# Gated delta rule, prompt: where in VectorE's order the value rows are scaled

### Which function is being tuned?

```python
M = jnp.where(strict, jnp.einsum('nbhid,nbhjd->nbhij', kb, kc) * gamma, 0.0)
Tinv = lax.linalg.triangular_solve(eye + M, eye, left_side=True, lower=True)
u = Tinv @ (vc * bc[..., None])
wk = Tinv @ (kb * jnp.exp(G)[..., None])
A = jnp.where(tril, jnp.einsum('nbhid,nbhjd->nbhij', qc, kc) * gamma, 0.0)
def step(S, inp):
    v_new = ui - wi @ S
    o = (qi * jnp.exp(Gi)[..., None]) @ S + Ai @ v_new
    S = S * jnp.exp(Gl)[..., None] + jnp.einsum('bhcd,bhce->bhde', ki * jnp.exp(Gl - Gi)[..., None], v_new)
    return S, o
```

### What was edited?

VectorE's order in a slot had `values(t)` behind the whole substitution of chunk t+1. The substitution is now cut behind its row 10, and `values(t)` stands in the cut. No instruction is added or taken away.

```diff
                 if now:
                     add_join(t, 0)
                 if nxt:
-                    substitute(t + 1, 6, BASE)
+                    substitute(t + 1, 6, 11)
                 if now:
                     values(t)
+                if nxt:
+                    substitute(t + 1, 11, BASE)
                 if new:
                     mask_grams(t + 2, (0,))
                 if now:
```

### What does the profiler show before the change?

The page is one execution under the profiler, slowest core; times in us unless marked ns, Lnnn a source line. Parts: engine busy times, 40 slices in busy tenths (PEclk is TensorE's granted clock), DMA queues, the critical chain, the costliest instruction groups (busy, mean ns, idle before and its releaser), DMA issues. The chain is left out here.

```text
span 4433.3 us, 64635 instructions
## 1 busy us (share of the span) xinstructions
PE 3850.3 (87%) x23996; PEld 3574.0 (81%) x23996; DVE 2240.9 (51%) x4008; ACT 939.4 (21%) x1746; POOL 1227.3 (28%) x929
## 2 busy tenths in 40 slices
PE   8997688766989889999999699776796889999996
PEld 8997477645763389999999599775785879999996
DVE  3264688343230226655656566326774266565654
ACT  2000333134332211111111222103542031111112
POOL 4221233221000123323332133214542243333321
PEclk9998789866799999999999899887887989999997
DMA  5244211031026211111110122222223121111111
GB/s 175 86 148 164 75 41 27 15 103 41 2 67 221 77 37 53 49 36 52 33 57 19 28 96 89 72 83 60 62 52 91 43 66 33 57 33 52 37 38 49
DMA packets 365128, 290.62 MB, mean 66 GB/s; under 512 B 100471, under 2 KB 325815, under 8 KB 364577
## 3 DMA queue, kind: packets, MB, share of 16 engines
q1 hardware_dynamic: 316904, 231.15, 18.0%
q10 hardware_dynamic: 48060, 57.33, 3.8%
HBM read 216.39 MB, written 73.99 MB: 66 GB/s over the span
## 5 line engine op out<-in xcount | busy, mean ns | idle before, releaser
L983 PE MATMUL fup_acc<-ffn_high,fup_wh 128*128 128x364 f32 (+1 forms) x2112 | 699.2, 331 | 39.4 <-POOL fup_wl L907 33.8
L984 PE MATMUL fup_acc<-ffn_low,fup_wh 128*128 128x364 f32 (+1 forms) x2112 | 697.9, 330 | 0.0
L985 PE MATMUL fup_acc<-ffn_high,fup_wl 128*128 128x364 f32 (+1 forms) x2112 | 695.7, 329 | 0.0
L983 PEld LDWEIGHTS fup_acc<-ffn_high,fup_wh 128*128 128x128 f32 x2112 | 400.1, 189 | 42.0 <-POOL fup_wl L907 32.8
L1143 DVE TENSOR_TENSOR trunk_xT<-fup_dn,trunk_xT 128x364 f32<-128x364 f32 x528 | 282.7, 535 | 245.5 <-PE fup_dn L1001 245.5
L984 PEld LDWEIGHTS fup_acc<-ffn_low,fup_wh 128*128 128x128 f32 x2112 | 400.2, 189 | 0.0
L985 PEld LDWEIGHTS fup_acc<-ffn_high,fup_wl 128*128 128x128 f32 x2112 | 400.0, 189 | 0.0
L999 PE MATMUL fup_dn<-fup_gh,fup_dh 128*128 128x364 f32 (+1 forms) x1056 | 348.3, 330 | 21.3 <-issue 21.3
L1000 PE MATMUL fup_dn<-fup_gl,fup_dh 128*128 128x364 f32 (+1 forms) x1056 | 347.3, 329 | 0.0
L1001 PE MATMUL fup_dn<-fup_gh,fup_dl 128*128 128x364 f32 (+1 forms) x1056 | 346.7, 328 | 0.0
L335 PE MATMUL p_acc<-p_wh,even_in_high 128*128 128x296 f32 (+1 forms) x936 | 281.6, 301 | 10.0 <-DVE even_in_low L374 7.4
(11 more groups left out here) (715 smaller groups left out, 8457.9 us busy)
## 6 DMA issues: line engine op xcount, KB each, us to landing
fup_ws<-in_ffn_w_up SPq DMA_DIRECT2D x88, 512.0 KB, 3.9
fup_ds<-in_ffn_w_down SPq DMA_DIRECT2D x22, 1024.0 KB, 5.9
fs_kp<-in_cache_fox_k SPq DMA_DIRECT2D x64, 256.0 KB, 3.0
fs_vp<-in_cache_fox_v SPq DMA_DIRECT2D x64, 256.0 KB
ev<-p_o ACTq DMA_DIRECT2D x104, 148.0 KB, 1.8
p_ws<-in_ev_w_in SPq DMA_DIRECT2D x12, 1184.0 KB, 6.8
qkv<-gqkv_conv ACTq DMA_DIRECT2D x24, 544.0 KB, 2.7
gqkv_ws<-in_od_w_in SPq DMA_DIRECT2D x24, 512.0 KB, 4.0
```

The lines of the kernel that those rows point to most:

```text
L983: pe.matmul(ps, wh[:, b, k], xh[:, k, c0:c0 + w_], start=(k == 0), stop=False)
L984: pe.matmul(ps, wh[:, b, k], xl[:, k, c0:c0 + w_], start=False, stop=False)
L985: mm = pe.matmul(ps, wl[:, b, k], xh[:, k, c0:c0 + w_], start=False, stop=(k == KD - 1))
```

### How long did it take before?

| what | value |
|---|---|
| time, median of 3 | 4436.97 us (4436.82 to 4441.56) |
| profiled execution | 4435.05 us, span 4433.3 us |
| busy in the span | PE 87%, DVE 51%, POOL 28%, ACT 21% |
| the stretch 3151.08 to 3195.20 us, one slot of the rule | 44.12 us: PE 35.37, DVE 32.75, ACT 21.42, POOL 20.74 busy |
| granted clock, 3159.65 to 3165.80 us | 0.86 |
| granted clock, 3165.80 to 3178.10 us | 0.51 |
| TensorE idle, released by the scaled values (L3643) | 28.7 us, 6 times |
| VectorE's waits from 3000 to 3340 us for the join (L3302) | 23.6 us, 12 times |
| the same for the products (L3261) | 20.0 us, 17 times |

### Faster or slower?

The edit hardly moved the run time (-0.31%).

| kernel | time, median | runs |
|---|---|---|
| before | 4441.32 us (4427.98 to 4451.92) | 20 |
| changed | 4426.17 us (4414.47 to 4441.43) | 20 |

The ratio of the changed kernel to the one before is 0.9969, with a 95% interval of 0.996 to 0.9977: faster by 10 to 18 us, where 29 were forecast, and above the stated range of 4396 to 4420 us.

What follows compares the result with a forecast made beforehand. The loop of substitution, scatter, loads and gather, 37.7 us, was to bound each slot. Gaining 5 us in six slots and losing 1 us in one gives 29 us: 4408 us, 8 in 10 between 4396 and 4420.

Steps and rivals of the forecast that it cites:

- TensorE would no longer stand idle for the scaled value rows: Gated rule's slots: TensorE's wait before the product, 6.12 us in the slot shown, 28.7 us over six, goes.
- keep its clock: TensorE goes straight from state products to product and join, without the fall to a granted clock of 0.51.
- VectorE would then find its products ready: VectorE's waits for operands behind the substitution go, up to 7.7 us of a 44.1 us slot.
- the length of the loop that gives some of it back: Substitution, scatter, loads and gather make a loop of 37.7 us, so at most 6.4 us a slot is gained.
- The slot that was read: The one slot of the kernel before used for the sum, taken as 44.1 us long.
- The time for which the queue is taken between the store and the gather: From the first store of solved blocks, scatter and loads of keys and values take the queue for 14.0 us.
- The gather: Bringing the next blocks through the queue takes another 8 us or so, ending with the last load.
- The substitution with the scaling in it: VectorE's substitution, join and scaling take about 15.3 us of the loop; the substitution ends 1.27 us later.
- The slots at the two ends: The prediction counted a loss of 1 us in the one slot that has no product to free.
- the way to no gain at all: Loop as long as the slot: later substitution end costs 1.27 us in seven slots, 4446 us; no separate chance given.
- they were turned 0.2 us ahead of the place of the cut: Value rows turned by 3157.87 us, row 10 ends at 3158.09 us: scaling starts there with hardly a wait.

### Why was the prediction wrong, and where?

**What held.** In one slot of the pipeline VectorE solves the blocks of one chunk row by row (the substitution), scales the value rows that TensorE has turned for another, and masks the products of a third, which TensorE cannot make before VectorE has read the turned rows out of their bank. The prediction said that TensorE would no longer stand idle for the scaled value rows and would keep its clock, and that VectorE would then find its products ready, up to 7.7 us a slot. TensorE's idle time before the product, 28.7 us in six slots, is gone. The granted clock behind it, 0.50 to 0.53 in all six, is 1.00 in five of them and 0.84 in the first. (TensorE now waits elsewhere: 13.5 us in these slots until VectorE has masked the products of an earlier use of the bank, where it did not wait before.) From the store of the solved blocks to the last masked block VectorE's part of a slot fell from 21.0 to 12.4 us, 8.6 us, of which 1.3 is the scaling that moved out of it. This is why the kernel became faster.

**The step that failed: the length of the loop that gives some of it back.** The prediction expected a loop to take over as the limit: the queue stores the solved blocks, scatters them and loads keys and values, then gathers the next blocks, and VectorE solves these. It took a slot of 44.1 us and put the loop at 37.7 us, from that at most 6.4 us a slot, of which it counted 5 in six slots, less 1 us in one more. The loop did take over, but it is longer, and the slot was shorter. From store to store, as means of six slots, it was 42.5 us before and 39.4 us after: 3.1 us a slot. The mechanism was right; these terms of the sum were mis-sized, each one against the gain:

- The slot that was read was the longest of the six: 44.1 us as read, 43.7 from store to store, against a mean of 42.5 us. That is 1.6 us a slot that was never there to be won.
- The time for which the queue is taken between the store and the gather was put at 14.0 us; it was 14.4 in the mean. The sum left out the load of a row of gates that stands ahead of the gather. It took 0.34 us in the slot that was read, but 1.81 us after the change in a slot where it is issued right behind the load of values, and there the gather left 3.3 us after the last mask.
- The gather was put at 8 us or so from its issue to the start of the substitution; it took 8.7. In the kernel before it took 7.6: from its last issue to the load that brings the blocks back it now took 2.2 us in place of 1.2.
- The substitution with the scaling in it was put at 15.3 us; it took 16.3 us. VectorE had to wait for the turned value rows after all, 1.0 us in the mean of the six slots and up to 1.7 us, and its multiplies took 7.4 us a slot where they took 6.6 before.

The three terms of the loop as the prediction stated them, 14.0, 8 and 15.3, add up to 37.3 and not to 37.7 us; measured they are 14.4, 8.7 and 16.3. The slots at the two ends lost 2.2 us, where 1 was counted. And the forecast was taken off a median of 4436.97 us of three runs, where 20 runs gave 4441.32: 4.4 of the 18.2 us by which it missed.

The prediction had named the loop of scatter and gather as the way to no gain at all, should it be as long as the slot. It does bind after the change, but 3 us shorter than the slot was, so the time fell all the same.

**The main cause: the engine that gained now waits for the DMA loop.** VectorE saves 8.6 us a slot in masking and gives back 5.4: 2.8 in a longer substitution, 1.3 of it the scaling, and 2.6 in a gather that is issued and lands later. Over the whole rule this left 16.5 us, 342.5 to 326.0. Two runs that shorten one part of the loop each show it. With the gather ahead of the loads of values and gates in the queue, the kernel took 4408.65 us (ratio to the kernel before 0.9928) and the rule's stretch 313.9 us; the same order in the kernel before changed nothing that can be measured (ratio 0.9992, 0.9978 to 1.0005). So the order of the queue became a limit through the change. With the substitution cut two rows later, so that the value rows are all but there when VectorE asks for them (it waits 0.1 us in the mean), the kernel took 4412.45 us (ratio 0.993) and the stretch 315.3 us. With both edits the stretch was 305.4 us.

**Why the value rows were late.** The prediction read in one slot of the kernel before that they were turned 0.2 us ahead of the place of the cut, behind row 10, and took that over. So it was in three of the six slots; in the other three they were turned 1.2 to 1.4 us behind it. In the changed kernel they were behind it in five of six, by 1.3 to 2.4 us. Right ahead of the turning TensorE makes a product (L3281) from the first join, which VectorE does after the first five rows of a substitution that starts when the gather lands. The trace names no releaser for that product ("issue"), but it starts as the first half of the join ends: at 3152.76 us, where the half took 0.69 us from 3151.96 us. TensorE's idle time ahead of it was 21.6 us in eight times before and 27.9 us after. The timeline of TensorE in the changed kernel, two slots:

```profile
3152.76 3.75 PE L3281 MATMUL gd_PS<-gd_XX,gd_NL 128*128 128x128 f32 x16 [5.27 <-issue]
3156.30 1.91 PE L3245 MATMUL gd_PS<-trunk_ident,gd_v 128*128 128x128 f32 x8
...
3193.60 2.02 PE L3281 MATMUL gd_PS<-gd_XX,gd_NL 128*128 128x128 f32 x16 [1.75 <-issue]
3195.46 1.04 PE L3245 MATMUL gd_PS<-trunk_ident,gd_v 128*128 128x128 f32 x8
```

The granted clock over most of the first pair of instructions and over the turning of the second:

```profile
3153.70:3158.10 4.40, 4.40 (x23) 4.40 (x22) 2.44 (x9) 2.14 (x6) 0.00 (x0) 0.50 0.00 0
3195.46:3196.40 0.94, 0.94 (x11) 0.94 (x10) 0.84 (x4) 0.74 (x2) 0.00 (x0) 1.00 0.00 0
```

After 5.27 us of idle time TensorE ran at 0.50 of its clock, that is at 1.2 GHz, the product took 3.75 us and the turning 1.91 us, and VectorE waited 1.72 us in its substitution. After 1.75 us of idle time the clock was 1.00 (2.4 GHz), the same work took 2.02 and 1.04 us, and VectorE did not wait at all. The length of that idle time does not decide it alone. The same product in two slots of the kernel before:

```profile
3154.97 2.02 PE L3281 MATMUL gd_PS<-gd_XX,gd_NL 128*128 128x128 f32 x16 [2.63 <-issue]
...
3242.70 3.60 PE L3281 MATMUL gd_PS<-gd_XX,gd_NL 128*128 128x128 f32 x16 [2.26 <-issue]
```

The granted clock was 1.00 over the first (3154.97 to 3157.70 us) and 0.54 over the second (3242.70 to 3246.30 us). So the slot that the prediction read was one of those with the full clock.

A late gather thus goes with a late turning and a wait in the substitution. That this link costs time is not shown: with the gather ahead of the loads, the wait for the value rows fell from 1.0 to 0.4 us a slot, but the multiplies took 8.1 us in place of 7.4, and the substitution was no shorter.

**What stays open.** Whether both edits together beat either one in the whole time: 4407.97 us against 4408.65 and 4412.45 us lies within the spread of the runs. How much of what VectorE saves comes from the product's earlier start and how much from TensorE's kept clock was not separated. Why the clock was full behind one short idle time and low behind another is not known.

### What carries over to other kernels?

When a change takes waits off an engine, add up the loop that will bind next part by part, with the order of each queue in it as it will be then: a transfer that was late enough to find its queue empty can find it full when it comes earlier. Take such sums from the mean of several slots, and do not assume that an operand which came 0.2 us early in one slot comes early in all of them: here it was 1.2 to 1.4 us late in half of the slots before anything was changed. The Trainium skill's page Perfetto Trace Analysis, section Optimization Strategy, advises to find the gaps of the engine one optimizes for and the semaphore behind each; the traces agree, with the addition that the gaps must be read again after the change (waits of 43.6 us for joins and products became 5.6, while 7.0 us for the turned rows came up inside the substitution and 8.7 us more for the gathered blocks).

### What did the runs show of the hardware?

A VectorE multiply with both inputs in SBUF that starts while GpSimd scales the state (L3572, also a multiply on SBUF) ended only behind it, by 0.25 to 0.41 us, in every slot of the six traces but one, where both started within 0.01 us of each other and the VectorE multiply took 0.53 us. Timelines of the kernel before, VectorE and GpSimd:

```profile
3160.41 1.72 DVE L3607 TENSOR_TENSOR gd_subP<-gd_subN,gd_subX 64x196 f32<-64x196 f32 x1
```

```profile
3159.73 2.05 POOL L3572 TENSOR_TENSOR gd_S<-gd_S,odd_gp_eg 128x1024 f32<-128x1024 f32 x1 [7.39 <-PE gd_PS L3322]
```

And of the changed kernel:

```profile
3119.89 2.06 DVE L3607 TENSOR_TENSOR gd_subP<-gd_subN,gd_subX 64x169 f32<-64x169 f32 x1
```

```profile
3119.75 1.90 POOL L3572 TENSOR_TENSOR gd_S<-gd_S,odd_gp_eg 128x1024 f32<-128x1024 f32 x1 [9.96 <-PE gd_PS L3322]
```

Before, row 14 of the substitution ended 0.35 us behind GpSimd's scaling (3162.13 against 3161.78 us); after, row 13 ended 0.30 us behind it (3121.95 against 3121.65 us), though the same row 13 took 0.44 us in the kernel before, where it had started ahead of GpSimd. The change thus shifts which rows of the substitution meet GpSimd, and how many: its multiplies took 6.6 us a slot before and 7.4 after. The Trainium skill's page SBUF — State Buffer, section SBUF: two separate sides, says that a VectorE instruction with two SBUF inputs and a GpSimd instruction that reads SBUF share a pair of ports, which the first to start holds for its whole instruction; these rows agree.

The time from the last issue of the eight gather transfers to the issue of the load that brings the blocks back also differed with what else was under way: 1.2 us in the mean before, 2.2 us where the loads of values and gates were issued just ahead of them, and 1.3 us where those were issued behind (1.6 us with the later cut as well).
